# Hybrid encoder trunk: single tiles with norms ahead in the last stage, router pieces behind single up tiles in merge, and a top-128 drawn from two halves

## What was changed

It has three parts.

- **Merge.** tail and late are cut into pieces for one b: turn (transposes and m_xt), route (router product), peak (maximum and exp), share (reciprocal and scaling) and late. One or two pieces of chunk c-1 stand behind each up tile of chunk c: turn behind ft = 0 and 2, route behind 1 and 3, peak behind 2 and 4, share behind 3 and 5, late behind 4 and 6. The norm of b=0 now stands on DVE ahead of the add of b=1. For the last chunk all pieces of b=0 stand ahead of those of b=1. The loop over chunks is written out.
- **TopK.** The sample's 1024 columns are two halves of 512. For each, 16 rounds draw its 128 largest. The first half is complete with chunk 1. The table ROUNDS says how many rounds DVE makes at which place. The two sorted lists are then joined by comparing the first with the reverse of the second, element by element, and taking the greater and its index.
- **The last stage.** The loop over pairs is written out by single tiles. The norm of tile t+2 stands ahead of the close of tile t. x has three buffers (XB), xn lies in the place of m_x, the square of the norm is written there too, and a load waits only for the sum of three tiles before.

```diff
-        def walk(split, up, tail, out, late, loop):
+        def walk(split, up, out, turn, route, peak, share, late, rounds):
+            def tail(c, ft):
+                if ft in (0, 2):
+                    turn(c, ft // 2)
+                if ft in (1, 3):
+                    route(c, ft // 2)
+                if ft in (2, 4):
+                    peak(c, ft // 2 - 1)
+                if ft in (3, 5):
+                    share(c, (ft - 3) // 2)
+                if ft in (4, 6):
+                    late(c, ft // 2 - 2)
             split(0)
-            up(0)
-            split(1)
-            out(0)
-            with loop(1, LAST) as c:
...
+            for c in range(CHUNKS):
+                for ft in range(FT):
+                    up(c, ft)
+                    if c:
+                        tail(c - 1, ft)
+                    rounds(c, "up", ft)
+                if c < LAST:
+                    split(c + 1)
+                rounds(c, "between", 0)
+                for b in range(2):
+                    out(c, b)
+                    rounds(c, "out", b)
+            for b in range(2):
+                turn(LAST, b)
+                route(LAST, b)
+                peak(LAST, b)
+                share(LAST, b)
+                late(LAST, b)
+
+        ROUNDS = {(2, "between", 0): 3, (2, "out", 0): 2, (2, "out", 1): 1, (3, "up", 1): 1, (3, "up", 3): 1, (3, "up", 5): 1, (3, "up", 7): 1,
+                  (3, "between", 0): 3, (3, "out", 0): 2, (3, "out", 1): 1,
+                  (LAST, "up", 7): 1, (LAST, "between", 0): 5, (LAST, "out", 0): 4, (LAST, "out", 1): 2}
...
+        H = N_SAMPLE // 2
+        self.rounds = [(slice(0, H), of(first, n)) for n in range(0, CAP_S, 8)] + [(slice(H, N_SAMPLE), of(second, n)) for n in range(0, CAP_S, 8)]
+        self.rounds += [(slice(N_SAMPLE, T), of(first, n)) for n in range(CAP_S, CAP, 8)]
...
+        self.some(dve, 2 * (CAP_S // 8) - self.at)
+        front, back = val[:, 0:CAP_S], self.val2[:, ::-1]
+        link(dve.tensor_tensor(self.mask[:, :], front, back, ALU.is_ge))
+        link(dve.tensor_tensor(front, front, back, ALU.max))
+        link(dve.tensor_copy(self.second[:, :], self.pos2[:, ::-1]))
+        link(dve.tensor_scalar(self.second[:, :], self.second[:, :], float(N_SAMPLE // 2), None, ALU.add))
         self.some(dve, len(self.rounds) - self.at)
         link(dve.tensor_copy(posf[:, :], pos[:, :]))
+        link(dve.tensor_tensor(posf[:, 0:CAP_S], posf[:, 0:CAP_S], self.second[:, :], ALU.subtract))
+        link(dve.tensor_tensor(posf[:, 0:CAP_S], posf[:, 0:CAP_S], self.mask[:, :], ALU.mult))
+        link(dve.tensor_tensor(posf[:, 0:CAP_S], posf[:, 0:CAP_S], self.second[:, :], ALU.add))
...
-            with loop(0, H - 1) as i:
-                for b in range(2):
-                    gate(i, b, 0)
-                    turn(i + b, 1 - b)
-                    gate(i, b, 1)
-                    close(i, b)
-                    norm(i + 1, b)
...
+            for t in range(NT):
+                gate(t, 0)
+                if t + 1 < NT:
+                    turn(t + 1)
+                gate(t, 1)
+                if t + 2 < NT:
+                    norm(t + 2)
+                close(t)
...
+            def load(t):
+                if t >= XB:
+                    sp.wait_ge(S2["res"][(t - XB) % 2], (t - XB) // 2 + 1)
+                sp.dma_start(x[:, t % XB, :], core.x_res[rows(t), :]).then_inc(x_in[t % XB], 16)
```

More of the change, by code:

```diff
@@ L1651, in _, with late @@
+            def late(c, b):
+                pe.wait_ge(S2["aff"][b], c + 1)
+                pe.transpose(ps[0:E, 6 + b, P:2 * P], lg[:, b, 1, :], core.ident[:, :]).then_inc(S2["aff_tr"][b], 1)
+            walk(skip, up, out, turn, route, skip, skip, late, skip)
         @block.scalar
@@ L1702, in late @@
-            def late(c):
-                for b in range(2):
-                    act.wait_ge(S2["aff_tr"][b], c + 1)
-                    act.activation(aff[:, ds(c * CW + b * P, P)], ps[0:E, 6 + b, P:2 * P], ACT.Copy).then_inc(S2["aff_out"][b], 1)
-            walk(split, up, tail, out, late, act.Fori)
+                b, use = ft % 2, c * (FT // 2) + ft // 2
+                if ft + 1 < FT:
+                    gate(c, ft + 1)
+                act.wait_ge(S2["sum"][b], use + 1)
+                if ft == 0:
+                    act.wait_ge(S2["out"][1], c)
@@ L1709, in _, with late @@
+            def late(c, b):
+                act.wait_ge(S2["aff_tr"][b], c + 1)
+                act.activation(aff[:, ds(c * CW + b * P, P)], ps[0:E, 6 + b, P:2 * P], ACT.Copy).then_inc(S2["aff_out"][b], 1)
+            walk(split, up, out, turn, skip, peak, skip, late, skip)
         @block.vector
@@ L1792, in late, with rounds @@
+            def rounds(c, where, n):
+                count = ROUNDS.get((c, where, n), 0)
+                if count:
                     for b in range(2):
-                        dve.wait_ge(S2["aff_out"][b], LAST)
-            walk(split, up, tail, out, late, dve.Fori)
+                        dve.wait_ge(S2["aff_out"][b], 2 if c < LAST else LAST)
+                    top.some(dve, count)
+            walk(split, up, out, skip, skip, peak, share, skip, rounds)
 class TopK:
@@ L2352, in close @@
                 act.activation(st[:, b, 6:7], st[:, b, 5:6], ACT.Sqrt).then_inc(S2["rt2"][b], 1)
-            def product(tiles):
-                for t in tiles:
-                    ahead.keep(act, t, PRODUCT_BANKS)
-            walk(norm, turn, product, gate, close, act.Fori)
+            walk(norm, turn, product, skip, close)
         @block.vector
```

391 lines of the change are left out of this document (176 added, 215 removed).

## What the kernel has to compute

```
merged = sigmoid(gate_a) * (o_attn @ w_attn_up) + sigmoid(gate_l) * (o_gla @ w_gla_up)
x = x + merged @ w_out
h = rms_norm(x, g_moe)
aff = softmax(h @ w_router)                   # 16 experts
gate, idx = top_k(aff.T, C)                   # each expert takes C tokens: 128 of the sample, 32 of the prompt
ye = (silu(h[idx] @ w_gate) * (h[idx] @ w_up)) @ w_down * gate      # added to x at idx
x = x + sigmoid(rms_norm(x, g_ple) @ w_ple_gate) * (p @ w_ple_proj)
y = rms_norm(x, g_final)
```

## Baseline

| | us |
|---|---|
| median of 3 runs | 2477.1 (2476.11 to 2477.12) |
| the profiled execution | 2476.66 |
| its span | 2475.1 |
| busy: PE | 2202.5 (89%) |
| busy: DVE | 901.7 (36%) |
| busy: ACT | 654.7 (26%) |
| busy: POOL | 179.8 (7%) |

### Its profile

How to read it: one execution, slowest core, us unless ns; L and a number is a source line. 1 busy time by engine, 2 the same in 40 slices (tenths; PEclk the granted TensorE clock), 3 DMA queues, 4 the chain that set the end, 5 groups by cost and what they waited for, 6 DMA issues and landing times. The chain is left out here.

```text
span 2475.1 us, 34081 instructions
## 1 busy us (share of the span) xinstructions
PE 2202.5 (89%) x14162; PEld 1941.4 (78%) x14162; DVE 901.7 (36%) x1643; ACT 654.7 (26%) x1187; POOL 179.8 (7%) x258
## 2 busy tenths in 40 slices
PE   5995978999999997799973999999999999999776
PEld 5995864555788776788862999999999999996554
DVE  4203654444385785533376111111111111113344
ACT  4210224554333433333311111111111111114333
POOL 0111110000000000010000000000011000000000
PEclk9998988999999998999885999999999999999888
DMA  3212311111313314533216677777777677671111
GB/s 137 97 65 86 107 57 28 22 22 22 122 56 103 99 64 137 171 122 124 102 43 238 223 238 265 243 249 265 257 243 255 234 252 262 227 245 50 51 51 51
DMA packets 195815, 352.05 MB, mean 142 GB/s; under 512 B 21440, under 2 KB 72768, under 8 KB 194272
## 3 DMA queue, kind: packets, MB, share of 16 engines
q1 hardware_dynamic: 177296, 286.24, 33.9%
q0 software_dynamic: 18384, 63.84, 8.0%
HBM read 295.57 MB, written 54.44 MB: 141 GB/s over the span
## 5 line engine op out<-in xcount | busy, mean ns | idle before, releaser
L2068 PE MATMUL ps<-e_x,e_raw 128*128 128x160 f32 x4096 | 560.4, 300 | 0.0
L2068 PEld LDWEIGHTS ps<-e_x,e_raw 128*128 128x128 f32 x4096 | 558.0, 191 | 0.5
L2068 PE MATMUL ps<-e_h,e_raw 128*128 128x160 f32 x2048 | 296.8, 300 | 0.0
L2068 PEld LDWEIGHTS ps<-e_h,e_raw 128*128 128x128 f32 x2048 | 281.6, 191 | 0.9
L2173 ACT ACTIVATE aff_hidden<-ps 128x160 f32<-128x160 f32 x128 | 38.8, 303 | 495.0 <-PE ps L2068 495.0
L158 PE MATMUL ps<-act_hi,w_hi 128*128 128x512 f32 (+1 forms) x384 | 144.6, 376 | 6.3 <-DVE w_lo L308 4.3
L2193 DVE TENSOR_TENSOR aff_hidden<-ps,aff_hidden 128x160 f32<-128x160 f32 x128 | 41.6, 325 | 285.2 <-ACT aff_hidden L2173 285.2
L868 PE MATMUL ps<-a_p,v_ones 128*128 128x512 f32 (+1 forms) x288 | 140.2, 569 | 0.0
L159 PE MATMUL ps<-act_lo,w_hi 128*128 128x512 f32 (+1 forms) x384 | 138.8, 361 | 0.0
L160 PE MATMUL ps<-act_hi,w_lo 128*128 128x512 f32 (+1 forms) x384 | 138.4, 360 | 0.0
L2201 DVE TENSOR_SCALAR e_y_s<-ps,gate_s 128x256 f32<-128x256 f32 x64 | 30.9, 483 | 272.5 <-PE ps L2118 272.5
(11 more groups left out here) (282 smaller groups left out, 3754.9 us busy)
## 6 DMA issues: line engine op xcount, KB each, us to landing
e_raw<-in_w_gate_e SPq DMA_DIRECT2D x32, 2048.0 KB, 7.9
e_raw<-in_w_up_e SPq DMA_DIRECT2D x32, 2048.0 KB, 12.2
e_raw<-in_w_down_e SPq DMA_DIRECT2D x32, 2048.0 KB, 8.5
w_raw<-in_w_blk SPq DMA_DIRECT2D x10, 1024.0 KB, 5.0
w_raw<-fm_scratch SPq DMA_DIRECT2D x80, 128.0 KB, 3.8
w_raw<-in_w_blk SPq DMA_DIRECT2D x16, 512.0 KB, 4.9
fm_scratch<-gate_out POOLq DMA_DIRECT2D x32, 256.0 KB, 2.3
tm_scratch<-m_x POOLq DMA_DIRECT2D x50, 128.0 KB, 2.0
```

Source lines behind the costliest of these rows:

```text
L2068: last = pe.matmul(ps[:, bank, 0:CAP], raw[slot][:, k, cols], src[:, k, :], start=(k == 0), stop=(k == KT - 1))
```

## Forecast, written ahead of the run

PE was taken to set the expert stage's pace, stopping for the norm in the last stage and for DVE's rounds in merge. Terms -6.4-14.4+6.7-16.1+2-67.3 = -95.5 on the 2475.1 span, plus 1.56+0.4, gave 2382 us, range 2373 to 2399.

## On the chip

The edit saved 3.7% of the run time.

The changed kernel takes 2385.5 us (median of 4 runs, 2381.34 to 2387.54) against 2477.1 us (2476.11 to 2477.94): a ratio of 0.9628, interval 0.9612 to 0.9645. That is 91.6 us less, where 95.5 were forecast. Its profiled execution took 2386.72 us with a span of 2384.9.

The account below looks back on a forecast made before the run.

Parts of the forecast that it names:

- The last stage: First to tenth sigmoid: norm ahead of close leaves PE 11.85 us a tile, 105.7 us instead of 172.97, -67.3.
- Rival 1: Last stage: DVE, with a margin of only 0.3 us, sets the pace; period 13.1, time 2392; chance 0.11.
- Chunks 1 to 4: Merge up to chunk 4's w_out: fewer PE stops and less low clock, -6.4 for chunks 1 to 3, -14.4 for chunk 4.
- PE's idle time goes, and 2.8 us a chunk of the low level with it: Merge, chunks 1 to 3: 3.65 us idle and 2.8 us low clock vanish per chunk, against 3.6 of new stops.
- Rival 2: Merge: stops at w_out and the router product take the clock down, w_out products keep 2.7 us each; 2393, chance 0.12.
- From w_out to the end of merge: Chunk 4's w_out and last router work: DVE's rounds and late(b=0) hold up b=1's transposes, +6.7, bounds +4 and +10.
- The rest of the selection: Exposed rounds after merge: four of 2.15 us on 512 columns plus joining, 16.4 us against 32.5, -16.1.
- The gathers: Before the first expert matmul: gathers land slower beside the running weight stream, +2, bounds 0 and 6.
- rival 3: Before the experts: gathers queue behind the weights, landing 37 us after merge rather than about 24; 2395, chance 0.04.
- Instruction supply (4): Written-out chunk and tile loops: PE waits 1.1 us for its sequencer in each chunk and tile, +16.5, 2398; chance 0.03.
- The slower one (5): Dense work isn't granted the full clock: last stage about 200 us, 2476, or 2495 with w_out; chance 0.02, half slower.
- That merge gains nothing (6): Merge, chunks 1 to 3: tail pieces wait for each other anyway, so no gain there; 2389, chance 0.05.

Follow-up runs that it names:

- router-later kernel: Changed kernel with the router product of b=0 one up tile later, and peak, share and late of b=0 later too: 2371.99 us.
- the kernel with all three edits: Changed kernel with selection rounds moved, both route products ahead of peak at merge's end, and the router product one tile later: 2366.17 us.
- the one with one list: Changed kernel with the old selection, one list of 1024 columns in 16 rounds instead of two halves: 2402.48 us.

## Afterwards

### Why the prediction was right, point by point

**The last stage** (-67.3, measured -67.8). The step of the argument was: norm ahead of close, so PE is left with its own work of 11.85 us a tile. The period is 11.8. That the order does it, and not the buffers, is shown by the run with norm behind. Rival 1 (DVE is the bound) is false as the kernel stands: I added up a margin of 0.3 us and it is 0.56. The extra operation shows that it decides just beyond, and that PE pays for it only when the 2 us margin at l_tl is used up: of 1.28 us added in each tile 2.4 us arrived in all.

**Chunks 1 to 4** (-6.4 and -14.4, measured -3.0 and -12.2). This is the part that was mis-sized, by 5.6 us in all. The stops themselves had been found: 2.3 us at w_out (2.15 in every chunk), and a router product that is held up by m_xt, longer with a round in front (forecast 1.3 and 3.4; measured 1.02 and 3.2). What failed is the step "PE's idle time goes, and 2.8 us a chunk of the low level with it", with the 4 us of it in chunk 4. Behind the 3.2 us stops PE works at the low level again, 1 us longer in the router product and 2 in the up tile, and three of four w_out products take 23.7 us instead of 22.05. Added up from the rows, with the router-later kernel for the full level, the low level costs some 9.7 us from chunk 1 to w_out of chunk 4 (6.5 behind the router stops, 3.2 in w_out of chunks 2 and 3), where the forecast had left some 2.9; the stops themselves came out 1.5 cheaper than forecast. I had priced stops by their length, although held the other part of the price, a router product of 3.59 us behind a stop. Rival 2 had this mechanism with a chance of 0.12 and a price of 11 us; it was about half true. The rounds moved (-7.1) and the router product later (-13.5) show the cause of the part behind the router stops. The cause of the part in the w_out products, a third of it, stays open; for them it was only shown that a shorter stop doesn't help.

**From w_out to the end of merge** (+6.7, measured +6.1). The transposes of b=1 were to start 38.8 us after w_out, because they stand behind late(b=0); they started after 38.2. Here the cost of the new order was real: the other order takes 3 us off this stretch.

**The rest of the selection** (-16.1, measured -15.6). 2.15 us a round, interpolated, was what a round took; the joining operations took 0.28 and 0.21 where 0.25 was assumed. Taken back alone, the halving costs 17.0 by the medians and 12.0 in the trace.

**The gathers** (+2, measured +2.9). The size was that of gathers in the midst of the expert stage (6.2 us against the 4.4 in the quiet start). The first ones of the changed kernel meet the stream at its fullest (DMA share 0.99 in the windows row) and land 7.0 to 7.1 us after issue, against 4.2 to 4.5 before: delayed, but not put behind the 35 us of weights, so rival 3 is false. The page "DMA: Bandwidth & Descriptors" of the Trainium skill (Queues, rings and completion order) has each engine take turns between queues, packet by packet; the landing times agree with it.

**The other rivals.** Instruction supply (4): PE waits for its sequencer in the same three places as before, none of them in merge or between tiles; the one at the last stage is the 1.1 us that stood in the earlier trace rows too; false. The slower one (5): 105 us of dense work got a granted clock of 1.00; false. Its price was added up too low, though: twice 105.7 is 211, not 200, so 2488 and 2507 should stand for 2476 and 2495. That merge gains nothing (6): chunks 1 to 3 gained 3.0, so not quite, but it was nearer to the truth than it looked.

**The sum.** Measured less forecast is 3.4+2.2-0.6+0.5+0.9 = +6.4 in the terms from merge to the gathers, +0.5 in the experts, and -0.7, -0.5 and -0.3 ahead of merge, in the last stage and in the tail: +5.4 in the spans (-90.2 for -95.5). In the times 3.9 of it show (2385.5 for 2381.6), since the profiled execution lies 1.2 us above the median of its runs, where that of before lay 0.4 below. The larger misses all lie on one side, so none was hidden by another.

### What to carry to other kernels

Ask of every stop not only how long it is but what runs behind it: here a 3.2 us stop cost 3 more in the matmuls that followed, and moving the waiting product by one piece of dense work was worth 13.5 us, about 12 of them by the rows. In a pipeline of tiles, put what the bounding engine waits for (the next tile's norm) ahead of what only closes this tile; more buffers gave nothing by themselves here. Ask too how much margin each product has: a second engine that is 0.6 us a tile too slow shows nothing until the margin is used up, so a short stage hides it. Side work that is spread between dense pieces should stay away from the place where the next piece's first input is made.

### What the runs showed that I had not expected

- The w_out product of 96 matmuls takes either 22.05 or 23.7 us, and the length of the stop ahead of it doesn't say which: behind 2.15 us it was 22.05 three times out of four in the router-later kernel and once out of four in the changed one, and behind 0.46 us it was 23.7 both times. What PE did just before the stop differs (router products ahead of the 0.46 us, up tiles ahead of the 2.15 us), but the chunks with up tiles ahead went both ways too. Nor does the code say it: up to w_out of chunk 4 the changed kernel, the one with the old last stage and the one with the last router work reordered are the same, and in chunk 1 this product took 22.07, 23.68 and 23.69 us, at a granted clock of 1.00, 0.93 and 0.93 (the windows rows of the first two stand below). The runs were not all on one chip, so the chip isn't separated from the execution either; but on one chip too it took 22.05 in one kernel and 23.7 in three others. What decides stays open; no run separates it.
- The up tile behind a router stop of only 1.0 to 1.1 us falls to the low level in some places and not in others: 4.2 to 4.45 us instead of 3.0 in five places of four kernels (twice where the rounds were moved), 3.0 in the others. That, like the w_out products, may be why runs of one kernel differ: the router-later kernel, which has no such stop, spread over 1.0 us in five runs, the changed one over 6.2 in four. But the kernel with all three edits spread over 2.8 and the one with one list, whose router stops beside up tiles are all short, over 9.4, so the length of the stops alone doesn't tell the spread.
- DVE, made 0.6 us a tile slower than PE in a stage of ten tiles, cost 2.4 us and not 6: for the first tiles the margin of l_tl pays, and PE only in the last four.

```profile
1076.04:1097.95 21.91, 21.91 (x97) 18.12 (x98) 5.75 (x9) 3.93 (x5) 1.08 (x2) 1.00 0.28 96
```

```profile
1074.43:1097.95 23.52, 23.52 (x96) 19.26 (x97) 5.75 (x9) 3.93 (x5) 1.07 (x2) 0.93 0.27 90
```

The first row is the w_out product of chunk 1 in the changed kernel, up to the next up tile, the second the same product in the changed kernel with the old last stage.
